# A two-layer attention trunk: the sparse half of the output projection goes first, and both differential mixtures are transposed through DRAM

## What was changed

Half 0 of the output projection is now the sparse half, from `w_out` rows 512 to 1023, and half 1 the differential one. Both differential mixtures are transposed by VectorE squares and DRAM, with TensorE transposing only the two sparse ones. The sparse values of block 0 and the transpose of their mixture are put between the products of the last input chunk. The orders of VectorE and SyncE are changed with them. The callback `within` runs after the high by high products when the half is 1, and after the products with the low activation when it is 0.

```diff
-T_MD0, T_MS0, T_MS1 = 10, 11, 12
-T_USES = 13
-DKS, PS0, MD1S, PS1 = range(3, 7)
+T_MS0, T_MS1 = 10, 11
+T_USES = 12
+DKS, PS0, MD0S, MD1S, PS1 = range(3, 8)
...
-                k0, c0, w = (u - IN_UNITS) // 2 * HALF * P, (u - IN_UNITS) % 2 * WIDTH, w_out
+                k0, c0, w = (1 - (u - IN_UNITS) // 2) * HALF * P, (u - IN_UNITS) % 2 * WIDTH, w_out
...
+            def put_mix(layer, b):
+                sp.wait_ge(mix_squares.sem, mix_squares.at(layer, b + 1))
+                put((MD0S, MD1S)[b], mix_buf[b], mix_put[b].sem)
+
+            def get_mix(layer, b):
+                sp.wait_ge(mix_put[b].sem, mix_put[b].at(layer, 16 * SQUARES))
+                sp.dma_start(mix_turned[b], scratch[(MD0S, MD1S)[b]].rearrange("p a t -> p (a t)")).then_inc(mix_landed[b].sem, 16)
...
                     if u == 0:
                         get_probs(layer, PS0)
+                        put_mix(layer, 0)
+                        put_probs(layer, PS1)
+                        get_mix(layer, 0)
+                        get_probs(layer, PS1)
+                        put_mix(layer, 1)
                     if u == 1:
-                        put_probs(layer, PS1)
-                        sp.wait_ge(mix_squares.sem, mix_squares.at(layer, 1))
-                        put(MD1S, mix_buf, mix_put.sem)
-                        get_probs(layer, PS1)
-                    if u == 2:
-                        sp.wait_ge(mix_put.sem, mix_put.at(layer, 16 * SQUARES))
-                        sp.dma_start(mix_turned, scratch[MD1S].rearrange("p a t -> p (a t)")).then_inc(mix_landed.sem, 16)
+                        get_mix(layer, 1)
...
-                def part_of(g, half):
+                def part_of(g, half, within=None):
...
+                    if within and half == 1:
+                        within()
...
+                    if within and half == 0:
+                        within()
...
                 second(18)
-                turn_mix(T_MD0, 0, 0)
-                first(19)
-                second(19)
-
-                pe.wait_ge(prob_landed[PS0].sem, prob_landed[PS0].at(layer, 16))
-                values(2, 0, v_dsa, [[slot(0, h)] for h in range(HEADS)], place(layer, SV, 0) + 1)
-
-                pe.wait_ge(t_drained.sem, t_drained.at(layer, T_MD0 + 1))
+
+                def sparse_values_0():
+                    pe.wait_ge(prob_landed[PS0].sem, prob_landed[PS0].at(layer, 16))
+                    values(2, 0, v_dsa, [[slot(0, h)] for h in range(HEADS)], place(layer, SV, 0) + 1)
+
+                first(19, sparse_values_0)
+                second(19, lambda: turn_mix(T_MS0, 0, 2))
+
+                pe.wait_ge(t_drained.sem, t_drained.at(layer, T_MS0 + 1))
                 out_part(0, 0, 0)
-                turn_mix(T_MS0, 0, 2)
 
                 pe.wait_ge(proj_moved.sem, proj_moved.at(layer, GROUPS))
                 out_part(0, 0, 1)
-
-                pe.wait_ge(t_drained.sem, t_drained.at(layer, T_MS0 + 1))
-                out_part(1, 0, 0)
 
                 pe.wait_ge(prob_landed[PS1].sem, prob_landed[PS1].at(layer, 16))
                 values(3, 1, v_dsa, [[slot(1 + h // 2, 2 * (h % 2) + t) for t in range(2)] for h in range(HEADS)],
                        place(layer, SV, 1) + 1)
+
+                pe.wait_ge(mix_split.sem, mix_split.at(layer, 1))
+                out_part(1, 0, 0)
+                turn_mix(T_MS1, 1, 3)
                 out_part(1, 0, 1).then_inc(y_done.sem, 1)
 
-                pe.wait_ge(mix_split.sem, mix_split.at(layer, 1))
+                pe.wait_ge(t_drained.sem, t_drained.at(layer, T_MS1 + 1))
                 out_part(0, 1, 0).then_inc(out_unit_used.sem, 1)
-                turn_mix(T_MS1, 1, 3)
                 out_part(0, 1, 1).then_inc(out_unit_used.sem, 1)
 
-                pe.wait_ge(t_drained.sem, t_drained.at(layer, T_MS1 + 1))
+                pe.wait_ge(mix_split.sem, mix_split.at(layer, 2))
                 out_part(1, 1, 0).then_inc(out_unit_used.sem, 1)
...
                 gate_diff(0)
+                turn_mix(0)
                 split_lo(layer, 20)
                 turn_probs(PS1, 14)
                 dve.wait_ge(subln_ready.sem, subln_ready.at(layer, 1))
                 gate_diff(1)
-                turn_mix()
-                drain_mix(T_MD0, m_hi, m_lo, 0, subln)
+                gate_dsa(0)
+                turn_mix(1)
+                drain_mix(T_MS0, h_hi, h_lo, 0)
                 split_lo(layer, 21)
-
-                gate_dsa(0)
+                split_mix(0)
                 split_lo(layer, 22)
-                drain_mix(T_MS0, h_hi, h_lo, 0)
+                gate_dsa(1)
                 split_lo(layer, 23)
-                split_mix()
-                gate_dsa(1)
+                drain_mix(T_MS1, h_hi, h_lo, 1)
+                split_mix(1)
                 weight_y(0)
                 residual(0)
-                drain_mix(T_MS1, h_hi, h_lo, 1)
```

More of the change, by code:

```diff
@@ L175, in build_trunk @@
         squares = mixn[:, :, :].rearrange("p b n -> p (b n)")
-        mix_buf, mix_turned = (sqT[:, i, :, :].rearrange("p f t -> p (f t)") for i in range(2))
+        mix_buf, mix_turned = ([t[:, i, :, :].rearrange("p f t -> p (f t)") for t in (sqT, iqT)] for i in range(2))
         prob_buf = {PS0: dkT[:, 0:2, :].rearrange("p f t -> p (f t)"), PS1: dqT[:, :, :, :].rearrange("p b f t -> p (b f t)")}
@@ L245, in build_trunk @@
         prob_landed = {n: count(f"prob_landed{n}", 16) for n in (PS0, PS1)}
-        mix_squares, mix_put, mix_landed = count("mix_squares", 1), count("mix_put", 16 * SQUARES), count("mix_landed", 16)
-        mix_split = count("mix_split", 1)
+        mix_squares, mix_split = count("mix_squares", BLOCKS), count("mix_split", BLOCKS)
+        mix_put = [count(f"mix_put{b}", 16 * SQUARES) for b in range(BLOCKS)]
+        mix_landed = [count(f"mix_landed{b}", 16) for b in range(BLOCKS)]
         subln_ready = count("subln_ready", 1)
@@ L261, in build_trunk @@
         pool_setup = sem("pool_setup")
-        ends = (S[1], T[1])
+        ends = (S[1], T[0])
         last_ms = st[:, 153:154]
@@ L545, in opening, with first @@
                                 mm.then_inc(proj_done.sem, 1)
-                def first(g):
+                def first(g, within=None):
                     if layer == 0 and g < 6:
@@ L558, in first, with second @@
                         pe.wait_ge(proj_moved.sem, proj_moved.at(layer, g - 1))
-                    mm = part_of(g, 0)
+                    mm = part_of(g, 0, within)
                     if order(layer)[g][1] == 1:
                         mm.then_inc(first_half_used.sem, 1)
-                def second(g):
-                    part_of(g, 1).then_inc(proj_done.sem, 1)
+                def second(g, within=None):
+                    part_of(g, 1, within).then_inc(proj_done.sem, 1)
                 def index_logits(j, b, pairs):
@@ L620, in out_part @@
                 def out_part(half, b, n):
-                    x_hi, x_lo = (m_hi, m_lo) if half == 0 else (h_hi, h_lo)
+                    x_hi, x_lo = (h_hi, h_lo) if half == 0 else (m_hi, m_lo)
                     u, tok = IN_UNITS + 2 * half + n, slice(b * P, (b + 1) * P)
@@ L1069, in drain_mix, with turn_mix, split_mix @@
                     ins.then_inc(t_drained.sem, 1)
[L1071 to L1078, removed]
+                def turn_mix(b):
+                    dve.wait_ge(mixn_ready.sem, mixn_ready.at(layer, b + 1))
+                    dve.transpose(mix_buf[b], mixn[:, b, :]).then_inc(mix_squares.sem, 1)
+                def split_mix(b):
+                    dve.wait_ge(mix_landed[b].sem, mix_landed[b].at(layer, 16))
+                    part = (slice(None), slice(0, HALF), slice(b * P, (b + 1) * P))
+                    src = mix_turned[b].rearrange("p (k t) -> p k t", k=HALF)
                     link(dve.tensor_scalar(m_hi[part], src, subln, None, ALU.mult))
@@ L1532 @@
     result = nc.dram_tensor("out", (1, SEQ, D_MODEL), F32, kind="ExternalOutput").ap()
-    scratch = [nc.dram_tensor(f"turned{i}", (P, HEADS if i in (PS0, MD1S) else BLOCKS * HEADS, P), F32).ap() for i in range(PS1 + 1)]
+    scratch = [nc.dram_tensor(f"turned{i}", (P, HEADS if i in (PS0, MD0S, MD1S) else BLOCKS * HEADS, P), F32).ap() for i in range(PS1 + 1)]
     build_trunk(nc, *args, scratch, result)
```

## The computation

```python
h = rms_norm(x, pre_w)
proj = h @ w_in                         # 1024 -> 4680
# differential attention: 4 heads, two softmax maps each, causal
attn = softmax(q0 @ k0) - lam * softmax(q1 @ k1)
oa = rms_norm(attn @ dv, subln_w) * (1 - lambda_init) * silu(dg)
# sparse attention: 4 heads, the top 64 causal keys of an indexer
score = sum_h relu(iq_h @ ik) * iw_h
ob = softmax(sq @ sk over the chosen keys) @ sv * silu(sg)
y = concat([oa, ob]) @ w_out            # rows 0..511 of w_out: oa; rows 512..1023: ob
x = x + rms_norm(y, post_w)
```

## Where the time went without the edit

| | before |
|---|---|
| time, median of 3 | 298.26 us (297.76 to 299.08) |
| profiled execution | 297.96 us, span 296.2 us |
| TensorE (PE) busy | 289.2 us, 98% |
| VectorE (DVE) busy | 234.8 us, 79% |
| ScalarE (ACT) busy | 164.5 us, 56% |
| share of PE in the chain that ended last | 95% |
| mean granted clock of TensorE | 0.999 of full speed |

### Its profile

How to read it: one execution, slowest core, us unless ns; L and a number is a source line. 1 busy time by engine, 2 the same in 40 slices (tenths; PEclk the granted TensorE clock), 3 DMA queues, 4 the chain that set the end, 5 groups by cost and what they waited for, 6 DMA issues and landing times.

```text
span 296.2 us, 4373 instructions
## 1 busy us (share of the span) xinstructions
PE 289.2 (98%) x1544; PEld 244.2 (82%) x1544; DVE 234.8 (79%) x474; ACT 164.5 (56%) x284; POOL 71.8 (24%) x116
## 2 busy tenths in 40 slices
PE   8999999999999999999999999999999999999992
PEld 8799877788877888888888988778887788888892
DVE  4755889988978999957984686968898799999343
ACT  5988663736357685503666854473743949651101
POOL 6449510203304112001070740002312140210101
PEclk9999999999999999999999999999999999999999
DMA  7999968567665968993059796947768297764012
GB/s 252 370 365 394 388 218 318 171 153 240 140 259 81 339 169 210 219 307 118 1 169 371 235 358 152 388 152 198 229 134 292 37 285 249 187 117 123 0 71 71
DMA packets 77173, 63.15 MB, mean 213 GB/s; under 512 B 47200, under 2 KB 54112, under 8 KB 77152
## 3 DMA queue, kind: packets, MB, share of 16 engines
q1 hardware_dynamic: 76864, 62.62, 68.4%
q10 hardware_dynamic: 288, 0.26, 0.3%
HBM read 56.06 MB, written 6.82 MB: 212 GB/s over the span
## 4 chain that ended last, share of the span: by engine, by line
PE 95%; DMA 2%; SPq 1%; DVE 0%; ACT 0%; issue 0%; POOLq 0%; DVEq 0%; POOL 0%; ACTq 0%
PE bank_a L475 21%; PE bank_a L480 20%; PE bank_a L484 20%; PE bank_a L632 7%; PE bank_s L632 7%; PE bank_o L609 4%; PE bank_a L492 3%; PE bank_t L454 3%; PE bank_s L593 2%; DMA w_raw<-in_w_in 2%; PE bank_s L585 1%; PE bank_s L573 1%; PE bank_t L632 1%; PE bank_o L480 1%; PE bank_s L480 1%; PE bank_o L484 1%
## 5 line engine op out<-in xcount | busy, mean ns | idle before, releaser
L1002 DVE TENSOR_TENSOR w_lo<-w_raw,w_hi 128x2048 fp32r<-128x2048 f32 (+1 forms) x46 | 99.9, 2178 | 16.6 <-ACT w_hi L775 16.3
L775 ACT ACTIVATE w_hi<-w_raw 128x2048 fp32r<-128x2048 f32 (+1 forms) x46 | 81.9, 1786 | 28.4 <-PE bank_a L484 20.6
L475 PE MATMUL bank_a<-w_hi,h_hi 128*128 128x512 f32 (+1 forms) x272 | 72.2, 387 | 0.0
L480 PE MATMUL bank_a<-w_hi,h_lo 128*128 128x512 f32 (+1 forms) x272 | 69.9, 378 | 0.0
L484 PE MATMUL bank_a<-w_lo,h_hi 128*128 128x512 f32 (+1 forms) x272 | 69.8, 378 | 0.0
L480 PEld LDWEIGHTS bank_a<-w_hi,h_lo 128*128 128x128 f32 x272 | 49.8, 188 | 9.7
L484 PEld LDWEIGHTS bank_a<-w_lo,h_hi 128*128 128x128 f32 x272 | 49.7, 188 | 9.5
L475 PEld LDWEIGHTS bank_a<-w_hi,h_hi 128*128 128x128 f32 x272 | 48.1, 188 | 10.6 <-issue 2.6
L1445 POOL TENSOR_TENSOR rt<-nat,tab 128x256 f32<-128x256 f32 x10 | 8.6, 858 | 104.0 <-ACT nat L830 104.0
L830 ACT ACTIVATE nat<-bank_a,st 128x512 f32<-128x512 f32 x20 | 13.6, 686 | 30.7 <-PE bank_a L484 30.7
L846 ACT ACTIVATE xt_pbuf<-xt_pbuf,st 128x128 f32<-128x128 f32 (+1 forms) x48 | 21.2, 443 | 14.7 <-DVE st L1151 14.7
(11 more groups left out here) (198 smaller groups left out, 423.7 us busy)
## 6 DMA issues: line engine op xcount, KB each, us to landing
w_raw<-in_w_in SPq DMA_DIRECT2D x30, 1024.0 KB, 6.6
w_raw<-in_w_out SPq DMA_DIRECT2D x8, 1024.0 KB, 5.9
w_raw<-in_w_in SPq DMA_DIRECT2D x8, 584.0 KB, 7.3
turned<-mixn SPq DMA_DIRECT2D x28, 128.0 KB, 2.7
prm<-in_rows SPq DMA_DIRECT2D x2, 705.0 KB, 7.4
w_raw<-in_w_in SPq DMA_DIRECT2D x2, 512.0 KB, 6.3
xres<-in_x SPq DMA_DIRECT2D x2, 512.0 KB, 9.6
dqT<-turned SPq DMA_DIRECT2D x2, 512.0 KB, 5.9
```

The lines of the kernel that those rows point to most:

```text
L475: pe.matmul(bank, h_hi[:, HALF * half + kk, tok], whi[:, kk, :], start=half == 0 and kk == 0, stop=False)
L480: pe.matmul(bank, h_lo[:, HALF * half + kk, tok], whi[:, kk, :], start=False, stop=False)
L775: act.activation(unit(w_hi, u), unit(raw, u), ACT.Copy).then_inc(hi_done.sem, 1)
L1002: dve.tensor_tensor(unit(w_lo, u), unit(raw, u), unit(w_hi, u).bitcast(F32), ALU.subtract).then_inc(lo_done.sem, 1)
```

## Forecast, written ahead of the run

TensorE, busy for 98% of the span, was taken to set the time. Two waits less the removed transposes, 2 x (0.2 + 0.6) - 0.92 = +0.7 us, gave about 299.0 us; the range was 297.5 to 300.3 us.

## On the chip

Run time stayed within half a per cent, up by 0.29%.

| | before | after |
|---|---|---|
| time, median | 298.67 us (15 runs) | 299.42 us (15 runs) |
| ratio after to before | | 1.0029, 95% interval 1.0018 to 1.0040 |
| profiled execution | 297.96 us, span 296.2 us | 299.57 us, span 297.8 us |
| TensorE busy | 289.2 us | 288.9 us |
| TensorE in the chain that ended last | 95% | 80% |

The change costs 0.75 us by the medians, 0.87 us by the ratio: slower, clear of noise, and within 0.5%. One of the 15 executions after took 748.43 us, for a reason that nothing here shows, and is left out of the ratio.

A forecast was written before the change was run, and what follows sets the result against it.

The forecast's parts named there:

- TensorE bounds the tails: In both tails TensorE's steps follow almost without a gap; only what leaves or waits in its order counts.
- Removing a transpose: One TensorE transpose of a mixture fewer per layer: 0.46 us saved each, 0.92 us for two layers.
- The wait for unit 23: Its low part stands behind block 1's gate on VectorE: 5.45 us against TensorE's 4.9, a 0.6 us wait per layer.
- The wait for the sparse mixture of block 0: At the transpose inside the last chunk, TensorE waits 0.1 to 0.3 us per layer for VectorE's squares and gates.
- the DRAM trips of both differential mixtures: The round trips through DRAM of both differential mixtures land before their use; no time was added for them.
- The sum: Both waits less the removed transposes: 2 x (0.2 + 0.6) - 0.92 = +0.7 us for the whole kernel.
- The absolute forecast: Time of the whole changed kernel: about 299.0 us, within 0.5% of before, on its slower side.

## Afterwards

### Why the prediction held, and where its smaller steps missed

The main cause of the loss is TensorE's wait for the low part of weight unit 23. VectorE makes it behind the gate of block 1's sparse mixture, and that gate can't start before TensorE's values of block 1 are done. The wait was 0.55 us in each layer. With only these two VectorE steps exchanged the kernel took 298.41 us, against 299.42 us for the changed kernel and 298.62 us for the kernel before in the same comparison, and TensorE's rows shortened by 0.57 and 0.59 us.

Below, a tail is the end of a layer on TensorE: from `second(18)`, the last but one half chunk, to the transposes of x in the first layer and to the last products in the second.

- **TensorE bounds the tails.** Held. It is busy 97% of the span after too, and giving back its waits gave back the time.
- **Removing a transpose saves 0.46 us per layer.** Held as a price on TensorE. Put back into the version with the low part ahead of the gate, the transpose took 0.36 us and 0.11 us of slower restart in the second layer. Not all of it is a saving of time, since without the transpose TensorE comes earlier to its next waits. With it back, the time grew by 0.88 us but the two tails by only 0.38 us, because two waits of 0.20 us (one for VectorE's gate, one for a landing) and the slower steps behind them, 0.15 us, went away.
- **The wait for unit 23, 0.6 us per layer.** Held: 0.55 us, and 0.57 to 0.59 us with the restart. The prediction's own terms, 5.45 less 4.89 us, give 0.56 us. It could be worked out from the kernel before since all its terms had rows: gate start behind the values, gate, low part, against values, one output part and a transpose.
- **The wait for the sparse mixture of block 0, 0.1 to 0.3 us per layer.** This step missed for the changed kernel: in its two traces the transpose stood 0.91 to 0.93 us behind its products in both layers, so the wait was at most 0.02 us. The prediction assumed that TensorE reaches the last chunk at the same distance ahead of VectorE as in the first trace of before. That distance moves with a read from DRAM that ends just ahead of the sparse scores. Where it landed after 6.0 or 6.1 us in the second layer, TensorE came late and the wait was nil. Where it landed after 5.6 us, the wait was there in that layer: 0.20 us with the low part ahead of the gate, 0.16 us with the changed kernel's order and its new DRAM tensor declared last. In the first layer no version had it.
- **A landing that the sum left out.** The prediction held that the DRAM trips of both differential mixtures land before use. They did: in the second layer block 0's low part was ready at 270.13 us and first used after 274.17 us, block 1's at 280.36 us and used after 286.37 us. But the values of block 0, moved about 4 us forward, meet the landing of block 0's sparse probabilities. In the first trace of the changed kernel, first layer, the read was issued at 113.72 us and landed 4.9 us later, and the values started at 118.63 us, 1.15 us after the products ahead of them and not 0.91: a wait of 0.24 us. In the second trace of the changed kernel it landed after 4.6 us and the wait was absent.
- **The sum.** Forecast +0.7 us; measured +0.75 us by medians and 0.5 to 1.2 us by the interval. Unit 23 less the removed transposes is only 1.16 - 0.92 = 0.24 us. The other half microsecond was to come from small waits, forecast at 0.2 to 0.6 us for both layers together. In one trace of the changed kernel 0.24 us of wait came from another place than named, in the other there was next to none, so the closeness of the sum owes much to luck. The absolute forecast, 299.0 us, started from 298.26 us for the kernel before, whose median over 15 runs is 298.67 us.

The first trace of each kernel alone would have misled. Their spans differ by 1.6 us, and 0.9 us of that is a late read in both layers: that of `sqT`, 512 KB from DRAM ahead of the sparse scores. A second trace of the kernel before had its read land after 6.3 us and TensorE wait 0.84 us for it. Declaring the new DRAM tensor last changed nothing (299.61 us).

The change trades a TensorE transpose for VectorE squares and trips through DRAM. The Trainium skill, "VectorE: DVE Perf Modes", section "The three transpose paths", states that VectorE transposes only 32x32 blocks and TensorE the full 128x128. The trace agrees in kind: the squares of one mixture took 0.71 us on VectorE, and four writes and a read through DRAM had to follow. By rows, VectorE's drain of a TensorE transpose took 0.71 + 0.75 us, and its split after the round trip 0.48 + 0.75 us beside the 0.71 us of squares, so VectorE does about 0.5 us more per mixture turned this way.

Left open: some 0.2 to 0.3 us between the tails' difference (0.4 to 0.7 us, 0.5 on average) and the time's (0.75 to 0.87 us, interval 0.5 to 1.2 us), which may be no more than their scatter; whether the read of `sqT` is late more often in the changed kernel, which four landings of before and four of after can't tell; and whether the version with the low part ahead of the gate beats the kernel before (ratio 0.9990, interval 0.9978 to 1.0002).

### What to carry to other kernels

When work leaves the engine that sets the time, look at what the orders of its helpers do next: a step that can't start until the busy engine has done something should not stand ahead of a step whose inputs are long there and which the busy engine needs first. Here the exchange of two VectorE steps decided between a loss of 0.29% and none that stands clear of noise. And before a difference of a microsecond between two traces is explained, trace the old kernel again and compare the stretch that the change touches.

### What the runs showed beyond the forecast

- The same 512 KB read of `sqT` from DRAM, issued between two weight loads of 1 MB, landed 5.4 to 6.3 us after its issue over seven traces. Six of the fourteen landings took 5.9 us or more. It ends just where TensorE wants it, so its scatter shows in the time. The Trainium skill, "DMA: Bandwidth & Descriptors", section "Latency and other measured facts", gives HBM access latency as 0.2 us on average and 2 us at high load; the 0.9 us of scatter is of that size, but no run here varied the load or shows that this is its source.
- The profile puts the wait of the sparse scores for this read down to "issue". In the second layer of the changed kernel the sum of issue time and landing, 240.00 + 6.0 us against a start at 246.12 us, shows that it is the read.
- A TensorE wait of 0.55 us cost 0.57 to 0.59 us: the products behind it restart slower, 1.04 us for the first four (277.90 to 278.94 us) where they took 1.01 behind a transpose without a wait (276.59 to 277.60 us).
